# S5 outputs bank by bank, and adaLN in other places and another form, in a two-layer hybrid trunk

### Which function is being tuned?

```python
def trunk(x, c, h0_re, h0_im, p, keep_v):
    for l in range(DEPTH):                       # DEPTH = 2, D = 1024, 2048 + 16 tokens a core
        mod = (silu(c) @ p['w_ada'][l] + p['b_ada'][l])[:, None, :]      # 1024 x 6144
        sh1, sc1, gt1, sh2, sc2, gt2 = jnp.split(mod, 6, axis=-1)
        h = rmsnorm(x, p['g_norm1'][l]) * (1.0 + sc1) + sh1
        pu, pv, ps, pga, pgb = split(h @ p['w_in'][l])                   # 1024 x 5120
        u = gelu(pu); v = rmsnorm(gelu(pv), p['g_v'][l])
        y_a = u * causal_chunk_mix(v, p['w_spatial'][l], p['b_spatial'][l])
        y_b, h_last = s5_branch(ps, ...)         # diagonal SSM scan, y = Re(C h) + D x,
                                                 # z = gelu(y), z * sigmoid(z @ w_glu + b)
        merged = sigmoid(pga) * y_a + sigmoid(pgb) * y_b
        x = x + gt1 * (merged @ p['w_out'][l])
        h = rmsnorm(x, p['g_norm2'][l]) * (1.0 + sc2) + sh2
        x = x + gt2 * (square(relu(h @ p['w_ff1'][l])) @ p['w_ff2'][l])
    return rmsnorm(x, p['g_final']), states, v of the samples
```

### What does the change do?

The S5 output step takes its banks one by one from bank 3 down to bank 0, with the within-chunk and the state matmuls of a bank together (step 0 does all its within-chunk matmuls first), and ScalarE waits for each bank alone. Layer 0's adaLN blocks 4 to 11 move into the first S projection and share one weight buffer, buffer 0. Blocks 0 to 9 of layer 1 are computed with the 32 columns of silu(c) stationary and the weights moving, in four column groups of TensorE, which leaves four partial sums as rows; VectorE splits them into two bf16 parts, and 8 small matmuls with a selection matrix add the four and turn them to columns, one feed-forward half later.

```diff
@@ weight_sequence / weight_slots
-        ada = list(range(4, 12)) if l == 0 else [10, 11]
+        ada = [] if l == 0 else [10, 11]
         seq += [("S", l, 0), ("S", l, 1)]
+        if l == 0:
+            seq += [("ada", 0, b) for b in range(4, 12)]
...
+    for name, l, b in SEQ:
+        if name == "ada" and l == 0 and b >= 4:
+            out.append(0)
+        else:
+            out.append(n % NWS)
+            n += 1
@@ TensorE
+        def ada_rows(l, b):
+            s = weights(("ada", l, b))
+            bank = banks.take(e, dve_done, ("parts", l, b))
+            for r in range(2):
+                for q in range(4):
+                    ins = h.matmul(bank[32 * q:32 * q + 32, :], lhsT=cs_bf[:, 4 * r + q, :], rhs=wts[:, s, 4 * r + q, :], start=(r == 0),
+                                   stop=(r == 0), skip_group_check=(r == 1), tile_position=(0, 32 * q))
+            ins.then_inc(mm_done.sem, mm_done.one(("rows", l, b)))
+
+        def ada_columns(l, b):
+            e.wait_ge(dve_done, dve_done.at(("parts", l, b)))
+            bank = banks.take(e, dve_done, ("mod", l, b))
+            for mm in range(4):
+                for i in range(2):
+                    ins = h.matmul(bank[:, 17 * mm:17 * mm + 17], lhsT=parts[:, i, 128 * mm:128 * mm + 128], rhs=sel[:, 0:17],
+                                   start=(i == 0), stop=(i == 1))
+            ins.then_inc(mm_done.sem, mm_done.one(("mod", l, b)))
@@ first_norm_and_s
                 s_tile(0, slots, ti, 0, 4)
                 if ti + 1 < 5:
                     stat(N, ti + 1)
+                if ti:
+                    ada(0, 3 + 2 * ti)
                 s_tile(0, slots, ti, 4, 8)
+                if ti < 4:
+                    ada(0, 4 + 2 * ti)
@@ s5_out, TensorE
-                yb = [banks.take(e, act_done, ("z", l, k, b)) for b in range(4)]
...
-                for b in range(4):
-                    for tau in range(2 * b + 2):
...
-                e.wait_ge(act_done, act_done.at(("state", l, 31)))
-                for b in range(4):
+                within = [(), (), (), (3, 2, 1, 0)] if k == 0 else [(b,) for b in range(4)]
+                for b in (3, 2, 1, 0):
+                    for wb in within[b]:
+                        yb[wb] = banks.take(e, act_done, ("z", l, k, wb))
+                        for tau in range(2 * wb + 2):
...
+                    e.wait_ge(act_done, act_done.at(("state", l, 31)))
                     for i2 in range(2):
@@ s5_out, ScalarE
-                e.wait_ge(mm_done, mm_done.at(("y", l, k, 3)))
-                for b in range(4):
+                for b in (3, 2, 1, 0):
+                    e.wait_ge(mm_done, mm_done.at(("y", l, k, b)))
                     done(h.activation(out=place(k, 2 * b, 2), ...
@@ VectorE
+        def split(l, b):
+            e.wait_ge(act_done, act_done.at(("wsR", l - 1, 1, 15)))
+            e.wait_ge(mm_done, mm_done.at(("rows", l, b)))
+            p = pst_of["parts", l, b]
+            done(h.tensor_copy(out=parts[:, 0, :], in_=p[:]))
+            last()
+            tt(parts[:, 1, :], p[:], parts[:, 0, :], ALU.subtract, ("parts", l, b))
...
             s_evac(ti - 1)
+            if ti > 1:
+                modulation(0, 1 + 2 * ti)
+            modulation(0, 2 + 2 * ti)
             advance(for_states, (0, 1, 2, 0, 0)[ti])
         s_evac(4)
+        modulation(0, 11)
```

### What does the profiler show before the change?

One profiled execution on the slowest core, in us unless ns is written; L12 is line 12 of the kernel. 1 busy time (PEld: TensorE's weight loads), 2 busy tenths in 40 slices (PEclk: granted clock), 3 DMA queues, 4 the chain that ended last, 5 costly groups with the idle time before them and its releaser, 6 DMA issues.

```text
span 2268.1 us, 38271 instructions; the slowest of 8 cores (2230.2 to 2268.1 us)
## 1 busy us (share of the span) xinstructions
PE 2008.1 (89%) x13512; PEld 1097.6 (48%) x13512; DVE 1267.8 (56%) x2907; ACT 918.4 (40%) x1847; POOL 156.2 (7%) x203
## 2 busy tenths in 40 slices
PE   1368999977899978999999997999689999999997
PEld 0235445543455535555554553555345455555553
DVE  5766877663166356665346188888135623434346
ACT  4664553434337433342207465344343742121203
POOL 1001011100000000011100100100010000000000
PEclk9978897878899989999999998999899999999998
DMA  9813252521634145765436432210264222222214
GB/s 194 184 56 59 38 77 39 70 48 59 126 73 95 16 77 113 130 126 98 75 68 149 125 58 42 32 38 17 71 126 118 38 38 38 38 38 38 38 20 150
DMA packets 156443, 171.86 MB, mean 76 GB/s; under 512 B 7712, under 2 KB 151200, under 8 KB 156128
## 3 DMA queue, kind: packets, MB, share of 16 engines
q0 software_dynamic: 91728, 99.40, 28.2%
q1 hardware_dynamic: 31088, 50.71, 7.1%
q10 hardware_dynamic: 33440, 19.31, 3.2%
HBM read 225.32 MB, written 32.96 MB: 114 GB/s over the span
## 4 chain that ended last, share of the span: by engine, by line
PE 68%; DVE 16%; DMA 6%; ACT 4%; issue 4%; ACTq 1%; DVEq 0%; POOL 0%; POOLq 0%
PE ps L337 52%; DVE sb_arena L1184 10%; PE ps L338 7%; PE ps L547 3%; DMA sb_wts<-w_in 3%; DVE sb_arena L772 2%; DMA sb_wts<-w_ada 2%; PE ps L555 2%; PE ps L451 1%; PE ps L359 1%; ACT sb_aux L632 1%; ACT sb_bA L1088 1%; DVE sb_aux L1184 1%; DMA sb_wts<-w_ff 1%; PE ps L484 1%
## 5 line engine op out<-in xcount | busy, mean ns | idle before, releaser
L337 PE MATMUL ps<-sb_hb,sb_wts 128*128 128x416 bf16 (+2 forms) x4480 | 943.0, 353 | 99.5 <-DMA sb_wts<-w_in 41.7
L337 PEld LDWEIGHTS ps<-sb_hb,sb_wts 128*128 128x128 bf16 x4480 | 442.8, 101 | 478.2 <-issue 146.1
L337 PE MATMUL ps<-sb_bA,sb_wts 128*128 128x416 bf16 (+1 forms) x1680 | 336.9, 341 | 10.2 <-DVE sb_x L1227 5.9
L1227 DVE SCALAR_TENSOR_TENSOR sb_x<-ps,sb_mod,sb_x 128x416 f32<-128x416 f32 (+1 forms) x400 | 247.6, 641 | 170.1 <-PE ps L338 169.8
L337 PE MATMUL ps<-sb_bB,sb_wts 128*128 128x416 bf16 (+1 forms) x1680 | 333.8, 339 | 5.7 <-DVE sb_bB L1184 5.7
L977 ACT ACTIVATE sb_tb<-ps 128x416 bf16<-128x416 f32 (+1 forms) x320 | 156.9, 515 | 347.2 <-PE ps L338 326.1
L337 PEld LDWEIGHTS ps<-sb_bA,sb_wts 128*128 128x128 bf16 x1680 | 165.3, 99 | 141.8 <-issue 15.9
L337 PEld LDWEIGHTS ps<-sb_bB,sb_wts 128*128 128x128 bf16 x1680 | 164.6, 98 | 135.6 <-issue 8.1
L338 PE MATMUL ps<-sb_hb,sb_wts 128*128 128x416 bf16 (+3 forms) x640 | 224.7, 351 | 0.0
L1184 DVE TENSOR_TENSOR sb_arena<-sb_arena,sb_s5c 128x512 f32<-128x512 f32 (+1 forms) x276 | 169.5, 645 | 14.5
L942 ACT ACTIVATE sb_hb<-sb_x 128x416 bf16<-128x416 f32 (+1 forms) x200 | 91.4, 532 | 165.8 <-DVE sb_x L1227 127.7
(11 more groups left out here) (146 smaller groups left out, 1720.5 us busy)
## 6 DMA issues: line engine op xcount, KB each, us to landing
sb_wts<-w_ff POOLq DMA_DIRECT2D x64, 512.0 KB, 8.2
sb_wts<-w_ada POOLq DMA_DIRECT2D x48, 512.0 KB, 9.6
sb_wts<-w_in POOLq DMA_DIRECT2D x40, 512.0 KB, 11.5
sb_x<-xT SPq DMA_DIRECT2D x8, 1664.0 KB, 22.1
sb_wts<-tctab POOLq DMA_DIRECT2D x16, 640.0 KB, 4.1
xs<-sb_x SPq DMA_DIRECT2D x4, 1664.0 KB, 6.0
sb_x<-xs SPq DMA_DIRECT2D x4, 1664.0 KB, 19.7
yT<-sb_x SPq DMA_DIRECT2D x4, 1664.0 KB, 6.3
```

The lines of the kernel that those rows point to most:

```text
L337: h.matmul(bank[:, 0:tn], lhsT=wts[:, s, k, 128 * mm:128 * mm + 128], rhs=bufk(src, k, t0, tn), start=(k == 0), stop=False)
L1227: done(h.scalar_tensor_tensor(out=x[:, m, 0:hc], in0=p[:, 0:hc], scalar=mod[:, gate + m, 0:1], in1=x[:, m, 0:hc], op0=ALU.mult, op1=ALU.ad ...
```

### How long did it take before?

| | |
|---|---|
| median of 3 runs (lowest) | 2259.36 us (2252.37) |
| the profiled execution's own time | 2269.66 us |
| its span, slowest of 8 cores (all cores) | 2268.1 us (2230.2 to 2268.1) |
| TensorE busy | 2008.1 us, 89% |
| VectorE busy | 1267.8 us, 56% |
| ScalarE busy | 918.4 us, 40% |
| chain that ended last | PE 68%, DVE 16%, DMA 6%, ACT 4%, issue 4% |
| DMA | 171.86 MB, mean 76 GB/s |

### Faster or slower?

The kernel now needs 1.1% less time.

The changed kernel took 2230.54 us, the median of 4 runs (2228.55 to 2230.89). Its ratio to the kernel before is 0.9886, 95% interval 0.9858 to 0.9914: about 26 us less.

A forecast was written before the change was run, and what follows sets the result against it. The prediction took TensorE to carry most of the chain that ended last, with something else ending the wait in four places. Its terms, 25 + 13 + 9 - 10 = 37 us less, gave 2222 us; it predicted 2221 us, range 2192 to 2244.

The forecast's parts named there:

- S5 outputs bank by bank: S5 outputs, both layers: banks taken one by one, last first, remove 23 us of Gelu waits and 2 at the GLU's start.
- a weight wait in GB: GB's second half, layer 0: with two adaLN blocks gone, the 12.63 us DMA wait goes; 13 us less.
- adaLN blocks leaving U to GB: Layer 0, V, U, GA and GB: six blocks off TensorE give 6 us, two scan waits some 3 more.
- the first S stage: First S stage: eight blocks through one buffer, 10 to 18 us each, end near 190 plus idle gaps; 10 us added.
- the new form of layer 1's blocks: Layer 1's adaLN blocks: shorter on TensorE but two VectorE passes each; counted as 0.
- The forecast's rival: First S stage: buffer turns at 18 us a block, stage ends 40 us later, kernel 2264 us; no separate chance given.

### Why the time fell by 26 us and not by 37

The forecast was 37 us less: 25 from S5 outputs bank by bank, 13 from a weight wait in GB, 9 from adaLN blocks leaving U to GB, 10 lost in the first S stage, and nothing for the new form of layer 1's blocks. The way of the change was right, the time of 2230.5 us lies inside the range, and the main term came out; three other terms were mis-sized, each too favourably. The terms as found, worked out below, add up to 10 to 16 us less, so the time came as near to the forecast as it did in part by luck.

**The main cause is the S5 stage, and it is shown.** With the bank order alone the kernel took 2232.2 us, 0.9894 of before (0.9837 to 0.9952); the whole change is at 0.9886. A step of before ran 20 within-chunk and 64 state matmuls and then waited 1.9 us for ScalarE's Gelus, because its four banks were taken together and the third of them had held the small sample sum that ScalarE empties last. Bank by bank the wait is gone, and a step takes 7.1 us in place of 8.4 or 10.1. Six steps of a layer went from 56.4 to 42.4 us in the mean of 8 cores, 28 us for both layers, against 25 forecast (23 us of these waits and 2 in front of the GLU, where the wait fell from 4.3 to 1.3 us).

Part of it is TensorE's clock, which the forecast had not. The granted clock is the share of the full 2.4 GHz that the core let TensorE have. Three stretches of before, core 4 (us, busy time of TensorE, weight loads, VectorE, ScalarE and GpSimd, granted clock, DMA share and GB/s): a step of 8.5 us, a step of 10.1 us, and of that second step the first 3.4 us after the wait.

```profile
1619.60:1628.10 8.50, 6.60 (x106) 3.86 (x110) 0.97 (x4) 3.38 (x9) 0.53 (x1) 1.00 0.25 80
1653.30:1663.40 10.10, 7.97 (x94) 4.22 (x94) 0.00 (x0) 2.14 (x5) 1.49 (x2) 0.83 0.69 105
1655.70:1659.10 3.40, 3.40 (x10) 1.35 (x11) 0.00 (x0) 0.00 (x0) 0.00 (x0) 0.50 1.07 157
```

And a step of after, core 0:

```profile
538.58:545.69 7.11, 7.11 (x104) 3.20 (x103) 0.98 (x4) 3.73 (x10) 0.53 (x1) 1.00 0.29 96
```

The 0.83 of the slow step is a mean: TensorE had waited, and from 1655.7 to 1659.1 us it was at 0.50, the lower level of 1.2 GHz, and in the rest of the step at 1.00. Half of these 3.4 us is the 1.7 us between 8.4 and 10.1. The fast step had the same wait and stayed at 1.00. In all four kernels with the old order (before, the move alone, and the two with the new form alone) at least 54 of 96 steps were slow; in the four with the new order (S5 alone, the whole change, the whole without the loads of blocks 4 to 11, the whole with the old form) none. So these steps fall to the lower level only where they have the waits, and not behind each wait; why one step falls and its neighbour doesn't is not shown. Of the 28 us some 12 are the clock (56 slow steps of 8 cores at 1.7 us) and 16 the waits: at 1.00 the gain is 1.3 and not 1.9 us a step, since the state matmuls in four groups of 0.64 us take 2.6 us and took 2.04 together. The forecast's 23 us for the waits was too much, and the clock made up for it. Its 5.73 us for 20 within-chunk matmuls was of a slow step; at 1.00 they took 4.05.

**The weight wait in GB: 13 us forecast, 2 to 4 found.** The forecast took the 12.63 us of a weight load, behind which ScalarE's state copies and the scan stood, as time off the kernel. The wait did go; of it TensorE had stood idle 8.45 us on core 4. The scan had stood behind it too. TensorE, and VectorE, which runs the scan, on core 4 of before:

```profile
487.53 2.58 PE L337 MATMUL ps<-sb_hb,sb_wts 128*128 128x416 bf16 x7 [8.45 <-DMA sb_wts<-w_in]
...
494.04 0.76 DVE L1184 TENSOR_TENSOR sb_arena<-sb_arena 128x256 f32<-128x256 f32 x2 [8.29 <-ACT sb_x L1054]
```

The failed step is to count this wait as time of the kernel. The S5 stage can't start its state matmuls before the scan's last state, and with the waits gone the scan's own work sets that: on the chain after, VectorE's scan runs from 444 to 510 us in steps of 3.06 us without a gap. From the first S5 kernel matmul to the first state matmul it took 48.4 us on core 4 and 45.6 on core 2 before, and 44.0 on core 0 after (469.1 to 513.1); TensorE waits 11.3 us there. This term and the next were added up, though both shorten the way to that one state: from U's first mixing matmul to the first state matmul the cores at full clock took 206 to 209 us before and 195 to 198 after, some 12 us for the 22 of both terms. Layer 1, with no block in that way, took 195 to 198 before already. What a removed wait gives has to be read at the next thing that both paths wait for. On top of the new S5 order, the move shortened GB's second half and S5 by 2 us (106.1 to 104.2).

**U to GB: 9 us forecast, 9 found** between kernels on cores at full clock (the median core went from 161.3 to 152.0 us). The forecast had 6 us of matmuls and 3 of scan waits. On core 2 of before the six blocks took 5.6 us, and 3.5 us were a wait for the first S5 table's load behind the last two blocks, so the last third was right by luck.

**The first S stage: 10 us forecast, 20 found.** The eight blocks share one weight buffer, so each load waits for the block before. The turn of load and use was sized well, the times at which it starts were not. Blocks 1, 4, 5, 6 and 8 of the eight after, core 0, with the tile in front of the fifth:

```profile
108.82 1.05 PE L369 MATMUL ps<-sb_cs_bf,sb_wts 128*128 128x17 bf16 x32
...
145.87 0.95 PE L369 MATMUL ps<-sb_cs_bf,sb_wts 128*128 128x17 bf16 x32 [1.85 <-DMA sb_wts<-w_ada]
...
160.32 2.58 PE L358 MATMUL ps<-sb_hb,sb_wts 128*128 128x416 bf16 x7 [8.76 <-DVE sb_bA L1319]
...
165.52 0.96 PE L369 MATMUL ps<-sb_cs_bf,sb_wts 128*128 128x17 bf16 x32
...
177.85 0.94 PE L369 MATMUL ps<-sb_cs_bf,sb_wts 128*128 128x17 bf16 x32 [2.89 <-DMA sb_wts<-w_ada]
...
204.09 1.00 PE L369 MATMUL ps<-sb_cs_bf,sb_wts 128*128 128x17 bf16 x32 [3.92 <-DMA sb_wts<-w_ada]
```

The last three turns took 12 to 13 us, as forecast. But the first block was used at 108.8 us and not from 85, and the fifth 19.6 us after the fourth, with its weights there: its place in TensorE's order came only after a tile that waited 8.76 us for VectorE. One buffer can't make up for such a turn. (The forecast's rival, a buffer that turns at 18 us a block, adds up to 2262 us and not to the 2264 it gave; no such turn was seen.) Without the loads of the eight blocks the stage took 199.4 us, so 11 of the 20 us are loads; the other 9 are there with the blocks' TensorE and VectorE work alone, where TensorE waits 33 us for VectorE's work in place of 27.3 to 29.4. How the rest divides was not tried.

**The new form: 0 forecast, 5 to 9 us of cost found** in the stage from the GLU to the next S (692.8 to 698.3 us, and 698.3 to 689.7 when only the form was put back). Alone it made the kernel slower, 1.0043 (1.0025 to 1.0060). The forecast set the two VectorE passes of a block against the shorter TensorE work and called it nothing. The cost stands partly in one place, a reload of tables by ScalarE's queue at the end of a feed-forward half, where the next half's weights begin to load. VectorE on core 2, before:

```profile
910.77 2.68 DVE L772 TENSOR_TENSOR sb_arena<-sb_arena 128x256 f32<-128x256 f32 x6 [6.16 <-DMA sb_arena<-Bic]
```

VectorE on core 2 after:

```profile
902.50 2.69 DVE L828 TENSOR_TENSOR sb_arena<-sb_arena 128x256 f32<-128x256 f32 x6 [11.44 <-DMA sb_arena<-Bic]
```

and TensorE there:

```profile
905.95 2.59 PE L358 MATMUL ps<-sb_hb,sb_wts 128*128 128x416 bf16 x7 [7.21 <-DVE sb_smp L1241]
```

The table's load of 128 KB landed 2.8 us after its issue before and 6.7 us after; the next weights' issue began 0.3 us behind it before (908.13 against 907.85 us) and 1.4 us ahead of it after (894.23 against 895.60). TensorE has waited 7.21 us, and its first seven matmuls take 2.59 us, the pace of the lower of its two clock levels, where they take 1.39 before the wait. Two VectorE passes of 0.68 and 0.69 us a block were the suspect. Leaving nearly all of them out gave 696.2 in place of 700.0 us in the stage and no gain in the kernel, and the wait was still there; why the new form meets the loads stays open.

**Cores and sums.** In the time of the slowest core the parts measured alone give -24, 0 and +10 us (the S5 order, the move of layer 0's blocks, the new form), and the whole -26: they don't add up. In the mean of the eight cores, over the runs behind the ratios, they nearly do: -30, +3 and +10 against -18 for the whole (2239.1 us before, 2209.5 with the S5 order alone, 2221.3 with the whole change). So in the slowest core the whole is no better than the S5 order alone, and in the mean of the cores it is some 12 us worse. The slowest core stood 13 to 19 us above the mean in the four kernels without the move and 9 to 12 in the four with it.

One reason can be seen: in the profile before, two cores stood at a low clock, between its two levels, from U to GB, and they were the slowest. Cores 4 and 6 before:

```profile
370.00:450.00 80.00, 80.00 (x432) 42.07 (x430) 55.45 (x133) 31.69 (x59) 8.30 (x9) 0.80 0.49 63
...
370.00:450.00 80.00, 79.47 (x566) 45.93 (x563) 65.98 (x145) 36.95 (x73) 7.28 (x11) 1.00 0.43 61
```

The stretch took 186 us on cores 4 and 5 and 160 to 162 on the others. With S5's banks alone it was 186 us on the slowest core too; in the four kernels with the adaLN move none of the profiled cores showed it (at most 154 us), but none did in the two kernels with the new form alone either, which don't have the move (at most 167 us). The whole change has such a stretch elsewhere: cores 0 and 1 had 0.81 from 230 to 270 us while core 2 had 1.00. The Trainium skill, on its page "TensorE: Matmul & The Clock Gate", section "Part 1: The HAM clock gate", has a limiter that takes a whole die to 13/16 of the clock. The level of 0.80 is near that; the reach doesn't agree, since core 6 of the same die had 1.00 in the same 80 us. Whether the move keeps the clock up there or these executions were lucky is not settled; it is the part of the 15 us from U to GB beyond the 9.

### What carries over to other kernels?

Where a stage takes several PSUM banks at once and another engine empties them in turn, take each bank at its first use and let its whole work end before the next: the emptying then hides behind the other banks. A short wait that comes back in every step of a dense stage can cost twice, here 1.9 us of waiting and in more than half of the steps another 1.7 us at the lower clock. Before counting a removed wait, look for the next event that the stage also needs (here a scan on another engine), count only up to it, and count it once where two terms lead to it. A single buffer for loads hides nothing once the order of the work makes one turn late, so size it by the places in the order and not by the sum of the loads.

### What did the runs show of the hardware?

With a 1.9 us wait in each, neighbouring S5 steps of one core ran at a granted clock of 1.00 throughout (8.5 us) or at 0.50 for 3.4 us after the wait (10.1 us); with no wait none of 384 steps in four kernels fell. The granted clock was 0.80 over 80 us on two cores of a die and 1.00 on cores 6 and 7 beside them. A 128 KB load on ScalarE's queue landed after 2.8 us in one kernel and after 6.7 us in the other, where GpSimd's weight loads had been issued 1.4 us ahead of it.
